# Attention scores: the two heads of a pair in turn, each in banks of its own

### Which function is being tuned?

```python
scores = jnp.einsum('bnqhd,bnkhd->bnhqk', qb, kb).astype(jnp.float32) * (dh ** -0.5)
...
scores = jnp.where(valid[None, :, None], scores + bias[None, None], -jnp.inf)
lse = jax.nn.logsumexp(scores, axis=-1)
p = jnp.exp(scores - lse[..., None])
out = jnp.einsum('bnhqk,bnkhd->bnqhd', p.astype(v.dtype), vb)
...
wts = jax.nn.softmax(jnp.stack(lses, axis=0), axis=0)
o = jnp.sum(wts[..., None] * jnp.stack(outs, axis=0).astype(jnp.float32), axis=0)
```

### What was edited?

`scores` is cut into four parts, and in each part the two heads follow one another. The 512 wide columns become two matmuls of 256. The narrow scores of head 1 leave bank 4 for bank 5 (bank 7 in the tail), in columns 256 to 511. A new table `TURN` assigns banks 6 and 7 in turn to the transposes of the weights and of the values, which had been in bank 5. VectorE adds the bias to both heads' wide scores, then to both heads' narrow ones, then takes the two maxima. The bank semaphore `b4` counts heads instead of pairs.

```diff
--- before.py
+++ after.py
@@ -205,7 +205,32 @@
     return of
 
 
+def turn_banks():
+
+    of, n = {}, 0
+    for t in range(72):
+        p, x = divmod(t, 9)
+        sets = []
+        r = {0: 0, 2: 1, 4: 2, 7: 3}.get(x) if p else None
+        if r is not None:
+            sets += [("p", 4 * p - 4 + r, 0), ("p", 4 * p - 4 + r, 1)]
+        if p and x == 0:
+            sets.append(("v", p - 1, 2))
+        if x in (7, 8):
+            sets.append(("v", p, x - 7))
+        if r is not None:
+            sets.append(("p", 4 * p - 4 + r, 2))
+        for key in sets:
+            of[key] = 6 + n % 2
+            n += 1
+    of["v", 7, 2] = 5
+    for u in range(28, 32):
+        of.update({("p", u, 0): 7, ("p", u, 1): 2, ("p", u, 2): 3})
+    return of
+
+
 BANK = banks()
+TURN = turn_banks()
 SL = slopes()
 
 
@@ -365,6 +390,10 @@
 
         return (self.lop, t + 1) if t < BYDVE else (self.lod, t + 1 - BYDVE)
 
+    def narrow(self, u, hh):
+
+        return 4 if hh == 0 else 5 if u < 29 else 7
+
     def squared(self, v, k):
 
         if k == 0:
@@ -374,10 +403,6 @@
 
 def chunk(buf, k):
     return buf[:, 512 * k:512 * k + 512]
-
-
-def plain(ap):
-    return ap
 
 
 def permuted(ap):
@@ -532,35 +557,40 @@
     group(ATT0, [(c.AH, c.AL, hkv), (c.H1H, c.H1L, hq), (c.AH, c.AL, hkv)], [(c.qk, x + 1) for x in range(3)])
 
     def turn_v(p, g):
+        b = TURN["v", p, g]
         q.wait_ge(c.vf, 3 * p + g + 1)
-        vacate(5)
+        vacate(b)
         q.wait_ge(c.d_bas, 16)
-        turn4(5, [c.VF[:, 128 * n:128 * n + 128] for n in range(4)], c.vt)
-        free[5] = (c.vv, 3 * p + g + 1)
+        turn4(b, [c.VF[:, 128 * n:128 * n + 128] for n in range(4)], c.vt)
+        free[b] = (c.vv, 3 * p + g + 1)
 
     def scores(p, r):
+
         i, u = p % 2, 4 * p + r
         QT, KT = c.QT[i], c.KT[i]
         q.wait_ge(c.qk, 6 * p + 6)
-        for hh in range(2):
-            po = slice(64 * hh, 64 * hh + 64)
-            vacate(2 + hh)
-            mm(PS[2 + hh][:, :], QT[po, 128 * r:128 * r + 128], KT[po, 0:512], True, True).then_inc(c.s0, 1)
-            if hh == 0:
-                vacate(4)
-            else:
-                q.wait_ge(c.s1, 2 * u + 1)
-            for g in (1, 2):
-                o = 512 * g + 128 * r
-                ins = mm(PS[4][:, 256 * hh + 128 * g - 128:256 * hh + 128 * g], QT[po, o:o + 128], KT[po, o:o + 128],
-                         hh == 0 and g == 1, True)
-            ins.then_inc(c.s1, 1)
-            free[2 + hh] = (c.b0, 2 * u + hh + 1)
-        free[4] = (c.b4, u + 1)
+        for part in range(4):
+            for hh in range(2):
+                po = slice(64 * hh, 64 * hh + 64)
+                if part < 2:
+                    b, n, out, qo, ko = 2 + hh, 256, 256 * part, 128 * r, 256 * part
+                else:
+                    g = part - 1
+                    b, n, out = c.narrow(u, hh), 128, 128 * part
+                    qo = ko = 512 * g + 128 * r
+                if part in (0, 2):
+                    vacate(b)
+                ins = mm(PS[b][:, out:out + n], QT[po, qo:qo + 128], KT[po, ko:ko + n], part in (0, 2), True)
+                if part == 1:
+                    ins.then_inc(c.s0, 1)
+                    free[b] = (c.b0, 2 * u + hh + 1)
+                elif part == 3:
+                    ins.then_inc(c.s1, 1)
+                    free[b] = (c.b4, 2 * u + hh + 1)
 
     def turn_p(p, r, x):
         u = 4 * p + r
-        b = 6 + (3 * u + x) % 2 if p < 7 else (7, 2, 3)[x]
+        b = TURN["p", u, x]
         q.wait_ge(c.nd, 2 * u + 2)
         vacate(b)
         turn4(b, [c.SB[u % 2][:, 512 * x + 128 * n:512 * x + 128 * n + 128] for n in range(4)], c.tr)
@@ -967,7 +997,7 @@
 
         q.wait_ge(c.vt, 3 * p + g + 1)
         q.wait_ge(c.pv, 4 * p - 4)
-        act(chunk(c.VV[p % 2], g), PS[5][:, :]).then_inc(c.vv, 1)
+        act(chunk(c.VV[p % 2], g), PS[TURN["v", p, g]][:, :]).then_inc(c.vv, 1)
 
     def exps(p, r):
         u = 4 * p + r
@@ -1436,20 +1466,21 @@
         q.wait_ge(c.tr, 3 * u - 3)
         q.wait_ge(c.d_att, 16)
         for hh in range(2):
-            head, o, z = 2 * p + hh, 768 * hh, 8 * (u % 2) + 4 * hh
+            o = 768 * hh
             q.wait_ge(c.s0, 2 * u + hh + 1)
-            stt(sb[:, o:o + 512], c.ATT[:, 128 * (3 - r):128 * (3 - r) + 512], float(SL[0][head]), PS[2 + hh][:, :],
+            stt(sb[:, o:o + 512], c.ATT[:, 128 * (3 - r):128 * (3 - r) + 512], float(SL[0][2 * p + hh]), PS[2 + hh][:, :],
                 ALU.mult, ALU.add).then_inc(c.b0, 1)
-            q.wait_ge(c.s1, 2 * u + 2)
+        for hh in range(2):
+            q.wait_ge(c.s1, 2 * u + hh + 1)
             for g in (1, 2):
-                ins = stt(sb[:, o + 384 + 128 * g:o + 512 + 128 * g], c.ATT[:, 768 + 128 * g:896 + 128 * g],
-                          float(SL[g][head]), PS[4][:, 256 * hh + 128 * g - 128:256 * hh + 128 * g],
-                          ALU.mult, ALU.add)
-            if hh:
-                ins.then_inc(c.b4, 1)
-                q.wait_ge(c.b4, u + 1)
-            else:
-                step(ins)
+                o = 768 * hh + 384 + 128 * g
+                ins = stt(sb[:, o:o + 128], c.ATT[:, 768 + 128 * g:896 + 128 * g], float(SL[g][2 * p + hh]),
+                          PS[c.narrow(u, hh)][:, 128 + 128 * g:256 + 128 * g], ALU.mult, ALU.add)
+            ins.then_inc(c.b4, 1)
+        for hh in range(2):
+            o, z = 768 * hh, 8 * (u % 2) + 4 * hh
+            q.wait_ge(c.b0, 2 * u + hh + 1)
+            q.wait_ge(c.b4, 2 * u + hh + 1)
             step(nc.vector.tensor_reduce(c.STAT[:, z:z + 1], sb[:, o:o + 768], AX_X, ALU.max))
             nc.vector.tensor_scalar(c.STAT[:, z + 1:z + 2], c.STAT[:, z:z + 1], -1.0, None, ALU.mult
                                     ).then_inc(c.mx, 1)
@@ -1467,7 +1498,7 @@
     def p_copy(p, r):
 
         u = 4 * p + r
-        b = 6 + (3 * u + 1) % 2 if p < 7 else 2
+        b = TURN["p", u, 1]
         q.wait_ge(c.tr, 3 * u + 2)
         q.wait_ge(c.pv, u - 1)
         nc.vector.tensor_copy(chunk(c.PT[u % 2], 1), PS[b][:, :]).then_inc(c.ptd, 1)
```

### What does the profiler show before the change?

How to read it: one execution, slowest core, us unless ns; L and a number is a source line. 1 busy time by engine, 2 the same in 40 slices (tenths; PEclk the granted TensorE clock), 3 DMA queues, 4 the chain that set the end, 5 groups by cost and what they waited for, 6 DMA issues and landing times.

```text
span 2868.1 us, 30436 instructions
## 1 busy us (share of the span) xinstructions
PE 2759.3 (96%) x12614; PEld 2195.6 (77%) x12614; DVE 1531.4 (53%) x2035; ACT 1061.6 (37%) x1488; POOL 387.3 (14%) x196
## 2 busy tenths in 40 slices
PE   5689999899999999899999999999999999999998
PEld 4568888677777777678888777788888777788886
DVE  7888867645545445564345555544344455443343
ACT  3333233443433334343234455432223455422231
POOL 3444544400000000000000001010010011010010
PEclk8799999999999999999999999999999999999999
DMA  7354645221112111122222221222222212222222
GB/s 274 129 211 178 255 165 210 104 82 66 68 60 74 59 64 69 45 88 95 89 103 96 96 74 59 84 93 100 92 90 100 97 72 74 74 103 96 89 99 70
DMA packets 45689, 297.18 MB, mean 104 GB/s; under 512 B 4976, under 2 KB 5104, under 8 KB 16368
## 3 DMA queue, kind: packets, MB, share of 16 engines
q1 hardware_dynamic: 45408, 294.71, 28.4%
q10 hardware_dynamic: 144, 0.52, 0.1%
HBM read 293.12 MB, written 2.10 MB: 103 GB/s over the span
## 4 chain that ended last, share of the span: by engine, by line
PE 89%; DVE 3%; ACT 1%; issue 1%; POOL 0%; DVEq 0%; ACTq 0%; POOLq 0%
PE PS L408 87%; PE PS L453 2%; DVE H2Lb L1204 0%; ACT H1H L791 0%; DVE XT L1207 0%; DVE WL L1204 0%; DVE AA L1204 0%; DVE AR L1226 0%; DVE H1L L1204 0%; DVE STAT L1453 0%; DVE SB L1207 0%; ACT WH L791 0%; DVE T1b L1204 0%; DVE T1c L1204 0%; DVE T0c L1204 0%
## 5 line engine op out<-in xcount | busy, mean ns | idle before, releaser
L408 PE MATMUL PS<-H1H,WH 128*128 128x512 f32 x2240 | 899.0, 401 | 34.4 <-DVE H1L L1204 28.6
L408 PE MATMUL PS<-H1H,WL 128*128 128x512 f32 x2240 | 880.1, 393 | 0.0
L408 PE MATMUL PS<-H1L,WH 128*128 128x512 f32 x2240 | 879.6, 393 | 0.0
L1204 DVE TENSOR_TENSOR WL<-RAW,WH 128x1024 fp32r<-128x1024 f32 (+1 forms) x330 | 435.3, 1321 | 379.5 <-ACT WH L791 378.7
L791 ACT ACTIVATE WH<-RAW 128x1024 fp32r<-128x1024 f32 (+2 forms) x409 | 450.0, 1102 | 268.8 <-PE PS L408 257.5
L408 PEld LDWEIGHTS PS<-H1H,WH 128*128 128x128 f32 x2240 | 425.2, 190 | 139.4 <-issue 40.5
L408 PEld LDWEIGHTS PS<-H1L,WH 128*128 128x128 f32 x2240 | 425.4, 190 | 91.1 <-issue 5.3
L408 PEld LDWEIGHTS PS<-H1H,WL 128*128 128x128 f32 x2240 | 424.9, 190 | 90.6
L1656 POOL TENSOR_TENSOR WL<-RAW,WH 128x1024 fp32r<-128x1024 f32 (+2 forms) x79 | 229.6, 2912 | 235.7 <-ACT WH L791 235.1
L1226 DVE CUSTOM_DVE_ANT_0 AR<-AR,COND,CO 128x1024 f32<-128x1024 f32 x112 | 237.4, 2161 | 0.4
L408 PE MATMUL PS<-H2Hb,WH 128*128 128x512 f32 x384 | 160.1, 417 | 11.0 <-DVE H2Lb L1204 11.0
(11 more groups left out here) (246 smaller groups left out, 3331.4 us busy)
## 6 DMA issues: line engine op xcount, KB each, us to landing
RAW<-stream SPq DMA_DIRECT2D x170, 1024.0 KB, 4.8
AR<-stream SPq DMA_DIRECT2D x56, 1024.0 KB, 6.9
RAW<-stream SPq DMA_DIRECT2D x64, 704.0 KB, 4.0
RT<-ret SPq DMA_DIRECT2D x2, 1536.0 KB, 6.2
RAW<-stream SPq DMA_DIRECT2D x4, 640.0 KB, 7.0
XT<-xt SPq DMA_DIRECT2D x2, 1024.0 KB, 9.0
y<-XT SPq DMA_DIRECT2D x8, 256.0 KB, 2.5
ATT<-att SPq DMA_DIRECT2D x1, 576.0 KB, 3.4
```

Of the source, the lines that this page charges most:

```text
L408: return nc.tensor.matmul(out, weights, moving, start=start, stop=stop, skip_group_check=True)
L1204: return nc.vector.tensor_tensor(out, a, b, op)
```

### How long did it take before?

| what | value |
|---|---|
| time, median of three | 2869.44 us (2867.78 to 2869.6) |
| the profiled execution | 2869.84 us, span 2868.1 us, mean granted clock 0.98 |
| TensorE matmul busy | 2759.3 us (96%) |
| VectorE, ScalarE, GpSimd busy | 53%, 37%, 14% |
| chain that ended last | PE 89%, 87% of the span on line 408 |
| attention stage | about 590 to 1180 us of the span |

### What did the forecast say?

TensorE was taken to bound the kernel where the change acts; 32 blocks giving back 1.01 us each, 32 us, took 2869.4 to 2837, and a little less gain for the tail made 2838 us, range 2828 to 2856.

### Faster or slower?

The kernel with the change took 2840.26 us (median of four; 2839.2 to 2841.03) against 2869.18 us before, likewise of four: a ratio of 0.99 with a 95% interval of 0.9888 to 0.9912, 28.9 us less. Run a second time beside before on another occasion it took 2838.92 against 2869.65 us, 30.7 us less.

A forecast was written before the change was run, and what follows sets the result against it.

The forecast's parts named there:

- TensorE bounds the stage: From 720 to 780 us TensorE is busy 60.00 of 60 us, so what it gives back there comes off the end.
- taken off about 1 us for the tail as a whole: From 1140 us on TensorE is busy 51.55 of 60 us and waits for others, so a little less gain.
- the scores would come to the pace of the values block: Score blocks, 2.47 us, reach the values' 1.46 us by alternating rows: 1.01 us from each of 32 blocks, 32 us.
- added weight loads might hold the overlap back to half the gain: In the score blocks, four added weight loads each leave a partial overlap and half the gain, 2853 us; no separate chance.
- new waits would be small: At banks 6 and 7, shared by transposed values and weights, copies are issued over a microsecond before; VectorE is half idle.
- A collision in bank 5: Head 1's narrow scores must leave bank 5 before the next values, some 4 us later; new waits should be small.

### Why was the prediction right, and where it was off?

Forecast was 2838 us, between 2828 and 2856, by an overlap of the two heads on TensorE. Measured were 2840.26 us, against 2869.18 before, and 2838.92 in a repeat, against 2869.65.

**The main cause is the order of the score matmuls.** The heads of a pair occupy rows 0 to 63 and 64 to 127 of the array. Taken in turn, their matmuls run side by side, and a score block takes 1.51 us in place of 2.47; 32 blocks give 30.7 us. With the heads put back one after the other and all else of the change kept, the block took 2.47 us and the kernel 2870.86 us. With the heads in sequence and the values' transposes also put back into bank 5 it took 2869.25 us beside 2869.65 of before; that same kernel with the heads in turn took 2836.52 us. So nothing else in the change shortens the kernel.

**That TensorE bounds the stage** was right. It stayed busy 60.00 of 60 us from 720 to 780 us after the change, and the stage, from the first scores to the last wait for VectorE behind them, fell from 576.8 to 545.9 us. Where the scores are woven into the gemms TensorE waits for nothing, and 27 blocks gave back 25.6 us, 0.95 each. The whole stage gave back 30.9 us, and that this is so near to 32 times 0.96 is partly luck: in the tail 1.06 us of new waiting stood against about 1.6 us less that was lost to a lower clock (an estimate from the stretch between two score blocks there: 14.98 us before, 12.43 after, 11.26 in a kernel whose clock did not fall there). The forecast had taken off about 1 us for the tail as a whole and had no term for the clock.

**That the scores would come to the pace of the values block** was right to 0.05 us. That block, the product of weights and values, streams the same 1536 columns, alternates between column halves of the array and takes 1.46 us. The term was put at 1.01 us a block and measured 0.96. In the Trainium skill, TensorEngine Tiling (Array Packing), Theoretical Speedup, a small dimension of at most 64 allows up to twice the speed; here 2.47 / 1.51 is a factor of 1.64, within that limit.

**That added weight loads might hold the overlap back to half the gain** was the forecast's way to 2853 us, and it did not come true. With the wide scores as single matmuls of 512 columns, 12 weight loads a block in place of 16, the block took 1.50 us. The starts of the loads show that the overlap inside a block is whole: two loads, one of each head, begin together, and a step of 512 columns of both heads takes 0.43 us, as long as one head's alone before. The block stands about 0.2 us above its bare steps, 0.10 in its first step and 0.10 between its last step and the next gemm, whatever the number of loads; why these two cost that is not shown. Partial alternation gives most of the gain: with only the wide scores in turn the block took 1.61 us and the kernel 2842.42 us.

**That new waits would be small, as the copies that free the shared banks are issued over a microsecond earlier**, held where the scores are woven into the gemms, and failed at one place in the tail. There ScalarE makes two casts of 2.12 us together ahead of the copy that frees the shared bank, and TensorE waited 1.00 and 0.86 us, where before had 0.49 us there and 0.31 us later. With the values' transposes put back into bank 5 the waits at these places were 0.49 and 0.98 us, 0.4 us less than with the change, and the kernel took 2836.52 us; its stage was 1.5 us shorter, mostly because the clock fell later in that profile. With the heads in sequence the same edit shortened the stage by 1.3 us, and there it was waiting. A collision in bank 5, between the second head's narrow scores and the values, cost nothing that a trace shows: TensorE was busy 477.00 of 477 us from 613 to 1090 us. So the shared banks bring no gain and some waiting in the tail.

Giving each head banks of its own is not what makes the kernel fast; with them and the heads in sequence it took 2870.86 us. That the new order needs them is argued and not shown. The Trainium skill says in the same page, Gotcha 1: PSUM Pressure, that row tiles cannot access one PSUM bank at the same time; no run here had both heads' narrow scores in one bank unordered, so no run shows it.

### What carries over to other kernels?

Where a contraction uses half of the array's rows and TensorE is the bound, look at the order of issue first: interleave matmuls of the two halves, each half writing a bank of its own (as here; one bank for both was not run), and price the gain by a block of the same trace that already alternates. Compare starts of blocks, not means of records; the records stay as long as they were while their summed busy time falls. When banks are dealt out anew, look at the tail apart, where the engine that frees a bank has other work in its queue.

### What did the runs show of the hardware?

Row halves overlap in plain float32, with matmuls as narrow as 128 columns. A score block took 1.50 us with matmuls of 512 and 128 columns in turn, 1.51 with 256 and 128, 1.61 with the narrow ones out of turn, and 2.47 in sequence.

TensorE does not keep the program's order between the halves. Before the change, head 1's first wide matmul stands behind all four narrow records of head 0 in the program, but a record of 0.69 us, as only wide ones have, starts with the first of the narrow ones, at 744.96 us, and the other three narrow ones start 0.1 to 0.3 us later. So even the block in sequence has one place where the heads overlap.

The granted clock falls in the tail. Windows of the kernel before (the stretch and its length, then busy us of TensorE's matmuls, its weight loads, VectorE, ScalarE and GpSimd; the clock is third from the end), and TensorE's timeline of the same stretch:

```profile
1140.00:1150.00 10.00, 7.03 (x40) 5.68 (x40) 5.58 (x8) 6.42 (x10) 1.85 (x3) 1.00 0.29 105
1150.00:1160.00 10.00, 10.00 (x50) 7.36 (x49) 7.37 (x15) 2.92 (x6) 1.35 (x1) 0.66 0.01 2
1160.00:1170.00 10.00, 10.00 (x68) 7.45 (x67) 4.31 (x10) 2.23 (x4) 0.00 (x0) 1.00 0.00 0
```

```profile
1149.42 3.14 PE L408 MATMUL PS<-KT,QT 64*128 64x512 f32 x12 [2.97 <-DVE PT L1473]
1152.50 0.79 PE L408 MATMUL PS<-H1H,WH 128*128 128x512 f32 x1
...
1164.40 2.54 PE L408 MATMUL PS<-KT,QT 64*128 64x512 f32 x12
1166.86 0.50 PE L408 MATMUL PS<-H1H,WH 128*128 128x512 f32 x1
```

In the window from 1140 to 1150 us TensorE was busy 7.03 us, with a wait of 2.97 us up to 1149.42; in the next the clock was 0.66, between its levels of 1.2 and 2.4 GHz, so it spent part of that window at the lower one. A score block took 1149.42 to 1152.50, 3.08 us, and 2.46 us again at 1164.40. After the change the same wait of 2.97 us was there, the window from 1120 to 1130 us had 0.83, and the score block took 1.93 us. With the values' transposes in bank 5 the clock stayed at 1.00 from 1120 to 1150 us behind a wait of 2.96 us, and the score block read 1.51 us; the clock fell there only after the next group of waits, to 0.80 from 1160 to 1165 us. So the same wait was not always followed by a lower clock. Where the fall lands differs from one profile to the next, and it moves a comparison of stages by one to three microseconds: the stretch from the 30th score block to the 31st took 14.98 us before, 12.43 after and 11.26 in the kernel whose clock stayed at 1.00 there.
